# An expert loop rebuilt: whole-row weight chunks, the down projection one block late, and 64-slot blocks multiplied in two passes

## The chip, the cores and the metric

The kernel runs on one core of one Trainium2 chip. The metric is device time in microseconds (us); the median over the runs of one kernel is given, and a profile shows one execution of it. TensorE (PE in the profile) multiplies, VectorE (DVE) and ScalarE (ACT) do elementwise work, GpSimd (POOL) issues the indexed DMAs, and SyncE (SP) issues the weight loads.

## The reference

One layer of an encoder, f32, 512 tokens of width 1024: a token mixer (windowed attention and a recurrent branch), then a mixture of experts, in which 32 experts serve the 4 best experts of each token. The change touches only the second part:

```python
logits = (xf @ w_router + b_router).astype(jnp.float32)
top_val, top_idx = lax.top_k(logits, TOP_K)          # 4 of 32
top_w = jax.nn.softmax(top_val, axis=-1)
...
gu = xb @ w_e1[e] + b_e1[e]                          # xb: tokens of expert e, w_e1[e]: 1024 x 2048
gate = jnp.minimum(gu[:, :D_EXPERT], SWIGLU_LIMIT)
up = jnp.clip(gu[:, D_EXPERT:], -SWIGLU_LIMIT, SWIGLU_LIMIT)
act = (up + 1) * (gate * jax.nn.sigmoid(SWIGLU_ALPHA * gate))
return act @ w_e2[e] + b_e2[e]                       # w_e2[e]: 1024 x 1024
...
y = jnp.einsum('tkd,tk->td', yrows[dest_by_assign], top_w)
```

With the inputs that the reference draws, the router gives the experts, sorted, 155, 123, 121, 116, 101, 94, 91, 90, 90, 87, 73, 68, 68, 67, 65, 62, 54, 54, 52, 50, 45, 44, 40, 36, 35, 30, 29, 27, 26, 24, 17 and 14 tokens (expert 0 has 101). One expert has more than 128.

## The kernel before

The mixer comes first (some 600 us), then routing (residual, second norm, router, ranks and tables of slots, lines 1256 to 1355), then the expert loop, then a tail that combines the four expert outputs of each token.

Everything is f32, and each f32 product is made of three passes of a rounded type (fp32r): with x = x_hi + x_lo and w = w_hi + w_lo, the passes are x_hi·w_hi, x_hi·w_lo and x_lo·w_hi (`PARTS`). So each weight chunk must be split on the chip after it has landed: ACT copies `raw` to `hi` in the rounded type (`hi_w`, line 890), and DVE subtracts, `lo = raw - hi`, in place (`lo_w`, line 1360). A chunk is 1 MB, 128 partitions x 2048 words. There are 12 `raw`/`lo` slots (`MS`) and 4 `hi` slots (`HS`): the `hi` copy of a chunk waits until PE has used the chunk four places before it.

The expert loop takes one block of up to 128 token slots per turn, in the order of the experts, and then further blocks for experts with more than 128 tokens: 32 + 1 = 33 blocks here. A block uses 12 chunks. Chunks 0 to 7 hold the up projection (a chunk is 512 rows x 512 columns of `w_e1`: two chunks for a half of the gate columns, two for the half of the up columns that goes with it, twice), chunks 8 to 11 the down projection (256 rows of `w_e2` each). PE's turn for one block, in order: 8 up chunks (a bias product ahead of each pair, 12 products of 128x128 by 128x512 per chunk), with the transposes of the activations (`turn_a`) worked in between, then 4 down chunks (12 products each, two bias products), with the transposes of the next block's tokens (`turn_x`) in between. Around it, ACT makes the `hi` parts of the turned tokens and activations (`hi_x`, `hi_a`), the sigmoid in two halves of 512 columns, and the copy of the result to `ysb`; DVE makes the `lo` parts (`lo_x`, `lo_a`), the clipped products of the activation in two halves (`glu_gate`, `glu_up`), and the selector of the bias row (`sel`). Each engine runs its instructions in the order written and waits on semaphores: `chunk_used` counts the chunks that PE has finished, `split_done` those that DVE has split.

POOL gathers the next block's tokens from a copy in HBM and scatters `ysb` to `yk_d`, with small ordering instructions (`tick`, line 612) between. SP loads each chunk of the next expert as soon as PE has used the chunk in its slot. The bias of the down projection is added by two products a block.

Of the kernel before, what the change touches and what calls it, by code (L numbers as in the profile page):

```python
# [13 lines left out]
ALU = mybir.AluOpType  # L14
# [32 lines left out]
MS = 12  # L47
HS = 4
# [64 lines left out]
W_MIX = len(WEIGHTS)  # L113

# [40 lines left out]
def hybrid_block(nc, a, out):  # L155
    with ExitStack() as ctx:
# [111 lines left out]
        route = z("route", [P, 40, NE], F32, 98)  # L268

        xg = z("xg", [P, D], F32, 64)  # L270
        xT = [z(f"xT{i}", [P, KT, P], F32R, 68 + 4 * i) for i in range(2)]
        sg, gmin, ucl = (z(n, [P, 512], F32, 76 + 2 * i) for i, n in enumerate(("sg", "gmin", "ucl")))
        act_h = z("act_h", [P, 2, 512], F32, 82)
        aT = [z(f"aT{i}", [P, KT, P], F32R, 86 + 4 * i) for i in range(2)]
        ysb = z("ysb", [P, D], F32, 94)
        sel = z("sel", [3 * NE, P], BF16, 116)
        onehot = z("onehot", [3 * NE, NE], BF16, 117)
# [4 lines left out]
        x2t = [z(f"x2t{i}", [P, 2, D], F32, (98, 118)[i]) for i in range(2)]  # L282
# [84 lines left out]
        n_rms = sem("n_rms")  # L367
        xe_in = sem("xe_in")
# [16 lines left out]
        over_done = sem("over_done")  # L385
# [8 lines left out]
        sg_done = sem("sg_done")  # L394
        glu_done = sem("glu_done")
        aT_ps = sem("aT_ps")
# [8 lines left out]
        x2t_in = sem("x2t_in")  # L405
        comb_done = sem("comb_done")
# [56 lines left out]
        def expert_src(e, i):  # L463

            if i < 8:
                half, what, kk = i // 4, (i // 2) % 2, i % 2
                c0 = what * DE + half * 512
                return w_e1[0, e, kk * 512:(kk + 1) * 512, c0:c0 + 512].rearrange("o (k p) n -> p (o k) n", p=P)
            r0 = (i - 8) * 256  # L470
            return w_e2[0, e, r0:r0 + 256, :].rearrange("o (k p) n -> p (o k) n", p=P)

        def expert_dst(i):
            return raw[i][:, :].rearrange("p (k n) -> p k n", k=4 if i < 8 else 2)
# [14 lines left out]
        def _(sp):  # L489
# [14 lines left out]

            sp.wait_ge(chunk_used, W_BA)
            for i in list(range(RS, 8)) + list(range(RS)) + list(range(8, MS)):
                if i < RS:
                    slot_free(sp, last_use[i])
                elif i == 8:
                    sp.wait_ge(chunk_used, W_MIX)  # L510
                sp.dma_start(expert_dst(i), expert_src(bass.DynSlice(0, 1), i)).then_inc(chunk_in[i], 16)

            sp.wait_ge(over_done, 1)
            sp.wait_ge(x2_out, 16)
            sp.wait_ge(xg_in, 16)
# [3 lines left out]
            def load_expert(e, b):  # L519
                for i in range(MS):  # L520
                    sp.wait_ge(chunk_used, b * MS + (W_MIX - MS + i + 1))
                    sp.dma_start(expert_dst(i), expert_src(bass.DynSlice(e, 1), i)).then_inc(chunk_in[i], 16)

            with sp.Fori(1, N_FIRST) as b:
                load_expert(b, b)

            sp.wait_ge(over_done, 1)
            n_last = sp.value_load(over_i[0:1, N_LAST + 1:N_LAST + 2], min_val=1, max_val=N_LAST)
            with sp.Fori(0, N_LAST) as t:
                with sp.If(n_last > t):  # L530
                    e = sp.value_load(over_i[0:1, bass.DynSlice(t, 1)], min_val=0, max_val=NE - 1)
                    load_expert(e, t + N_FIRST)
# [3 lines left out]
            sp.wait_ge(y_out, n_last * 16 + 16 * N_FIRST)  # L536
# [9 lines left out]
        def _(pool):  # L546
# [38 lines left out]

            pool.wait_ge(tab_done, 1)
# [5 lines left out]
            def gather(at):  # L592

                g.tensor_copy(idx_now[:, 0:1], tok_i[:, at:at + 1]).then_inc(idx_done, 1)

            def gather_dma():
                pool.indirect_dma_start(out=xg[:, :], out_offset=None, in_=h2_d[:, :],  # L597
                                        in_offset=bass.IndirectOffsetOnAxis(ap=idx_now[:, 0:1].bitcast(U32), axis=0),
                                        bounds_check=SEQ - 1, oob_is_err=False).then_inc(xg_in, 16)

            def scatter_dma():
                pool.indirect_dma_start(out=yk_d[:, :], out_offset=bass.IndirectOffsetOnAxis(  # L602
                    ap=idx_now[:, 1:2].bitcast(U32), axis=0), in_=ysb[:, :], in_offset=None,
                                        bounds_check=SEQ * TOPK - 1, oob_is_err=False).then_inc(y_out, 16)

            gather(0)
            pool.wait_ge(idx_done, 1)
            gather_dma()

            def tick(n):  # L610

                return g.tensor_tensor(ticks[:, n:n + 1], eps[:, :], eps[:, :], ALU.add)  # L612

            def iteration(b, first=False):

                pool.wait_ge(xT_ps, b * 2 + 2)
                pool.wait_ge(xg_in, b * 16 + 16)
                g.tensor_copy(idx_now[:, 0:1], tok_i[:, bass.DynSlice(b + 1, 1)]).then_inc(idx_done, 1)  # L618
                pool.wait_ge(idx_done, b * 2 + 2)
                tick(0)  # L620
                gather_dma()
                if not first:
                    pool.wait_ge(y_out, b * 16)
                tick(2).then_inc(ysb_free, 1)
                g.tensor_copy(idx_now[:, 1:2], asg_i[:, bass.DynSlice(b, 1)]).then_inc(idx_done, 1)  # L625
                pool.wait_ge(idx_done, b * 2 + 3)
                pool.wait_ge(y_done, b + 2)
                tick(1)
                scatter_dma()

            iteration(0, first=True)
            with pool.Fori(1, N_FIRST) as b:
                iteration(b)
            pool.wait_ge(over_done, 1)
            n_last = pool.value_load(over_i[0:1, N_LAST + 1:N_LAST + 2], min_val=1, max_val=N_LAST)
            with pool.Fori(0, N_LAST) as t:
                with pool.If(n_last > t):
                    iteration(t + N_FIRST)
# [3 lines left out]
        def _(act):  # L642
# [1167 lines left out]
```

## Time and profile before

| what | value |
|---|---|
| median of 3 runs | 1910.46 us (1909.6 to 1911.0) |
| span of the profiled execution, first to last instruction | 1906.3 us |
| PE, DVE, ACT, POOL busy, share of the span | 92%, 83%, 64%, 24% |
| DMA moved in the execution | 519.73 MB, mean 273 GB/s |
| expert weight chunks loaded | 396 of 1 MB |

The profile gives no time of its own for the profiled execution beside the span; the median of the runs is 4.2 us above that span, which is what lies around it. Shares are means over stages with different limits: the expert loop takes the larger part of the span and has to be read from its own stretch of time.

### The profile page before, as it was taken

The numbers are of one execution on the slowest core, as the hardware profiler recorded it, in microseconds if no ns is written. First come the engines' busy times: TensorE is split into PE (matmuls) and PEld (weight loads), VectorE is DVE, ScalarE is ACT, GpSimd is POOL, SyncE is SP. The second block draws the span as 40 slices with busy tenths as digits, with TensorE's granted clock in tenths as the row PEclk, the third lists the DMA queues.
The fourth block names the chain that finished last, engine by engine and source line by source line (L and its number), as shares of the span: only waits on it lengthen the run. The fifth ranks groups of instructions, "written<-read, shape, count | busy, mean of one in ns | idle before, by whom it ended". The sixth has DMA issues, their size and how long they took to land.

```text
span 1906.3 us, 23822 instructions
## 1 busy us (share of the span) xinstructions
PE 1750.2 (92%) x7923; PEld 1393.8 (73%) x7923; DVE 1579.9 (83%) x1491; ACT 1227.0 (64%) x1188; POOL 465.7 (24%) x276
## 2 busy tenths in 40 slices
PE   2899999989896599999999999999999999999990
PEld 2667677867675577887887787787787787887780
DVE  5778755765447689999999999999999999999996
ACT  2256832456422277788788788778778778778761
POOL 0400000100000014234234235225324324324430
PEclk9899999999997599999999999999999999999995
DMA  7434155121155289999999999999999999999945
GB/s 309 129 133 137 47 171 198 62 67 67 45 193 215 78 323 377 371 366 371 367 358 360 366 356 371 367 358 359 363 364 366 365 361 370 363 353 355 364 141 222
DMA packets 232936, 519.73 MB, mean 273 GB/s; under 512 B 18370, under 2 KB 51490, under 8 KB 229282
## 3 DMA queue, kind: packets, MB, share of 16 engines
q1 hardware_dynamic: 217194, 491.21, 71.4%
q0 software_dynamic: 10384, 17.24, 2.5%
q10 hardware_dynamic: 5320, 10.80, 1.6%
q8 instruction: 22, 0.36, 0.1%
q14 instruction: 16, 0.13, 0.0%
HBM read 513.94 MB, written 23.59 MB: 282 GB/s over the span
## 4 chain that ended last, share of the span: by engine, by line
issue 46%; PE 20%; POOL 16%; DVE 8%; ACT 6%; DMA 3%; POOLq 1%; ACTq 0%; DVEq 0%; SPq 0%
PE ps L1478 9%; POOL ticks L612 5%; POOL idx_now L625 4%; POOL idx_now L618 3%; PE ps L1663 2%; PE ps L1678 2%; POOL xg L597 2%; POOL yk_d L602 2%; PE ps L1746 1%; DMA xt<-x_dram 1%; PE ps L1592 1%; ACT hi L672 1%; PE ps L1545 1%; ACT prob L793 1%; DVE acc L966 1%
## 5 line engine op out<-in xcount | busy, mean ns | idle before, releaser
L1360 DVE TENSOR_TENSOR lo<-raw,hi 128x2048 fp32r<-128x2048 f32 x396 | 891.3, 2285 | 57.9 <-ACT hi L890 57.8
L890 ACT ACTIVATE hi<-raw 128x2048 fp32r<-128x2048 f32 x396 | 733.6, 1912 | 29.0 <-PE ps L1746 28.6
L1746 PE MATMUL ps<-hi,xT 128*128 128x512 f32 x2112 | 697.5, 404 | 0.0
L1746 PEld LDWEIGHTS ps<-hi,xT 128*128 128x128 f32 x2112 | 399.3, 189 | 79.3
L1746 PE MATMUL ps<-lo,xT 128*128 128x512 f32 x1056 | 412.5, 391 | 0.0
L612 POOL TENSOR_TENSOR ticks<-eps 128x1 f32<-128x1 f32 x99 | 170.7, 1724 | 755.0 <-ACT ysb L920 751.4
L1765 PE MATMUL ps<-hi,aT 128*128 128x512 f32 x1056 | 355.0, 402 | 0.0
L1478 PE MATMUL ps<-hT,hi 128*128 128x512 f32 x720 | 237.6, 404 | 16.6 <-DVE qbd L1169 8.1
L1765 PEld LDWEIGHTS ps<-hi,aT 128*128 128x128 f32 x1056 | 198.5, 188 | 43.0
L1746 PEld LDWEIGHTS ps<-lo,xT 128*128 128x128 f32 x1056 | 199.4, 189 | 39.5
L1765 PE MATMUL ps<-lo,aT 128*128 128x512 f32 x528 | 206.1, 390 | 0.0
L1478 PEld LDWEIGHTS ps<-hT,hi 128*128 128x128 f32 x720 | 136.9, 190 | 54.3 <-issue 15.7
L900 ACT ACTIVATE aT<-ps 128x512 fp32r<-128x512 f32 x66 | 39.6, 600 | 180.9 <-PE ps L1721 180.9
L1478 PE MATMUL ps<-hT,lo 128*128 128x512 f32 x360 | 141.4, 393 | 0.0
L672 ACT ACTIVATE hi<-raw 128x2048 fp32r<-128x2048 f32 (+1 forms) x39 | 69.4, 1780 | 95.2 <-DMA raw<-w_in_dram 39.6
L981 DVE TENSOR_TENSOR lo<-raw,hi 128x2048 fp32r<-128x2048 f32 (+1 forms) x39 | 83.0, 2127 | 57.3 <-ACT hi L672 57.3
L1765 PEld LDWEIGHTS ps<-lo,aT 128*128 128x128 f32 x528 | 99.5, 189 | 18.1
L597 POOL DMA_INDIRECT xg<-h_d,idx_now x34 | 92.9, 2732 | 7.0 <-issue 6.2
L1478 PEld LDWEIGHTS ps<-hT,lo 128*128 128x128 f32 x360 | 68.5, 190 | 17.3 <-issue 3.8
L589 POOL MEMSET xg<- 128x1024 f32 x1 | 1.0, 1000 | 317.1 <-DVE tok_i L1342 317.1
L885 ACT ACTIVATE xT<-ps 128x512 fp32r<-128x512 f32 x68 | 37.0, 596 | 63.6 <-PE ps L1716 63.6
L1725 PE MATMUL ps<-bpart,sel 96*128 96x512 bf16 x198 | 71.7, 389 | 3.1 <-DVE xT L1365 3.1
(271 smaller groups left out, 2056.4 us busy)
## 6 DMA issues: line engine op xcount, KB each, us to landing
raw<-w_e_dram SPq DMA_DIRECT2D x396, 1024.0 KB, 6.4
raw<-w_ada_dram SPq DMA_DIRECT2D x24, 1024.0 KB, 7.5
raw<-w_in_dram SPq DMA_DIRECT2D x15, 1024.0 KB, 6.1
raw<-w_merge_gate_dram SPq DMA_DIRECT2D x8, 1024.0 KB, 5.4
yk<-yk_d SPq DMA_DIRECT2D x4, 2048.0 KB, 14.5
raw<-w_branch_rnn_dram SPq DMA_DIRECT2D x8, 640.0 KB, 4.4
raw<-w_branch_attn_dram SPq DMA_DIRECT2D x4, 1024.0 KB, 4.9
raw<-w_out_dram SPq DMA_DIRECT2D x4, 1024.0 KB, 4.8
```

The costliest lines, as they stand in the source:

```text
L597: pool.indirect_dma_start(out=xg[:, :], out_offset=None, in_=h2_d[:, :], in_offset=bass.IndirectOffsetOnAxis(ap=idx_now[:, 0:1].bitcast(U3 ...
L612: return g.tensor_tensor(ticks[:, n:n + 1], eps[:, :], eps[:, :], ALU.add)
L618: g.tensor_copy(idx_now[:, 0:1], tok_i[:, bass.DynSlice(b + 1, 1)]).then_inc(idx_done, 1)
L625: g.tensor_copy(idx_now[:, 1:2], asg_i[:, bass.DynSlice(b, 1)]).then_inc(idx_done, 1)
L672: s.activation(hi[hi_slot(w)][:, 0:c], raw[n % RS][:, 0:c], ACT.Copy).then_inc(hi_done, 1)
L890: s.activation(hi[i % HS][:, :], raw[i][:, :], ACT.Copy).then_inc(hi_done, 1)
L981: v.tensor_tensor(lo[n % RS][:, 0:c], r[:, 0:c], hi[hi_slot(ww)][:, 0:c].bitcast(F32), ALU.subtract).then_inc(split_done, 1)
L1360: v.tensor_tensor(lo[i][:, :], raw[i][:, :], hi[i % HS][:, :].bitcast(F32), ALU.subtract).then_inc(split_done, 1)
L1478: last = mm(ps[:, bank, :], wk[:, k, c0:c0 + P], acts[xa][:, k0 + k, :], start=start and k == 0 and q == 0, stop=stop and k == kn - 1 and ...
L1725: mm(ps[:, bank, :], sel[:, :], bpart[:, c0:c0 + 512], start=True, stop=False)
L1746: last = mm(ps[:, bank, :], xT[xa][:, 4 * kk + k, :], wk[wa][:, k, :], start=False, stop=kk == 1 and k == 3 and q == 2)
L1765: last = mm(ps[:, 4 + h, :], aT[xa][:, 2 * (i - 8) + k, :], wk[wa][:, k, h * 512:(h + 1) * 512], start=False, stop=i == MS - 1 and k == 1 ...
```

## The change

1. **Whole-row chunks.** An up chunk is now 128 rows x 2048 columns of `w_e1` (8 KB of one row to each partition), so each of the 8 up chunks feeds all four PSUM banks of the up projection, and no bank is complete before the eighth chunk. A down chunk is 256 rows with two rows side by side in a partition.
2. **Down projection one block late.** The turn of block b is the 8 up chunks of block b and then the 4 down chunks of block b-1. The activation of block b (sigmoid and clips, now over 1024 columns at once) is computed during those down chunks.
3. **Experts sorted by count** (expert 0 first) into places: the 16 larger ones take the even places and 128 slots (A blocks, `CAP_A`), the 16 smaller ones the odd places and 64 slots (B blocks, `CAP_B`); tokens beyond that go to further blocks of 64 slots. With the counts above that is 16 A blocks, 16 B blocks and one further block (155 - 128 = 27 tokens). The places are computed on DVE from the counts, and SP reads the expert's number from a table for each load.
4. **Two passes for B blocks.** The stationary tile of a B block holds x_hi of 64 slots in columns 0 to 63 and x_lo in columns 64 to 127, so w_hi and w_lo pass once each: 8 products per chunk in place of 12. The upper 64 partitions of the result then have to be added to the lower ones: ACT copies them to `low`, and PE adds them with a product by a shifted identity `down` (`fold_up`, 4 products, and `fold_y`, 2 products).
5. **Around it.** The down bias leaves the loop: it is added in the tail as a product of the dense routing weights with `b_e2`. A first sigmoid stands ahead of the loop. The loop over blocks runs over pairs (one A and one B block). `x2t` is loaded after the loop.

```diff
+CAP_A, CAP_B = 128, 64
...
+            if i < M1:
+                return w_e1[0, e, i * P:(i + 1) * P, :].rearrange("o p n -> p (o n)")
...
+            def iteration_a(b):                      # ACT
+                hi_ws(b, 0, 4)
+                hi_a(b, CAP_B)
+                act.wait_ge(chunk_used, b(MS, UP0))
+                y_copy(b, 2, CAP_A)
+                hi_ws(b, 4, 7)
+                hi_x(b, CAP_B)
+                hi_ws(b, 7, 11)
+                up_complete(b)
+                sigmoid(b, CAP_A)
+                hi_w(b, 11)
...
+            def glu_clip(b, cap):                    # DVE
+                v.tensor_scalar(act_h[0:cap, :]..., ps[0:cap, 2:4, :], LIMIT, -LIMIT, ALU.min, ALU.max).then_inc(glu_read, 1)
+                dve.wait_ge(sg_done, b(1, 1))
+                v.tensor_scalar(gmin[0:cap, :]..., ps[0:cap, 0:2, :], LIMIT, None, ALU.min).then_inc(glu_read, 1)
...
+            def iteration_a(b):                      # DVE
+                lo_ws(b, 0, 4)
+                lo_a(b, CAP_B)
+                lo_ws(b, 4, 7)
+                lo_x(b, CAP_B)
+                lo_ws(b, 7, 9)
+                select(b, CAP_B)
+                lo_w(b, 9)
+                dve.wait_ge(chunk_used, b(MS, UP0 + M1))
+                glu_clip(b, CAP_A)
+                lo_w(b, 10)
+                glu_out(b, CAP_A)
+                lo_w(b, 11)
+
+            def iteration_b(b, nb, before, after, late=False):
+                lo_ws(b, 0, 5)
+                lo_a(b, before)
+                lo_ws(b, 5, 8)
+                if not late:
+                    lo_x(b, after)
+                lo_w(b, 8)
+                select(b, after)
+                lo_ws(b, 9, 11)
+                if late:
+                    lo_x(b, after)
+                dve.wait_ge(low_used, nb(1, 0))
+                glu_clip(b, CAP_B)
+                lo_w(b, 11)
+                glu_out(b, CAP_B)
...
+            def iteration_a(b):                      # PE
+                up_start(b)
+                for i in range(M1):
+                    split(b, i)
+                    up_chunk(i, CAP_A)
+                    if i == 1:
+                        turn_a(b)
+                    if i == 4:
+                        pe.wait_ge(aT_done, b(1, 0))
+                        turn_x(b(16, 32))
+                down_start(b)
+                for i in range(M1, MS):
+                    split(b, i)
+                    down_chunk(i, CAP_B)
+
+            def iteration_b(b, nb, y=True, late=False, over=False, first=False):
+                up_start(b)
+                for i in range(M1):
+                    split(b, i)
+                    up_chunk(i, CAP_B)
+                    if i == 1:
+                        turn_a(b)
+                    if i == 4 and y:
+                        fold_y(nb, 1)
+                    if i == (M1 - 1 if late else 5):
+                        pe.wait_ge(aT_done, b(1, 0))
+                        turn_x(b(16, 32))
+                down_start(b, first)
+                for i in range(M1, MS):
+                    split(b, i)
+                    down_chunk(i, CAP_B if over else CAP_A)
+                    if i == M1 + 1:
+                        fold_up(nb)
```

The engine names behind three of the `def` lines are added here; the rest is the diff's text, with two long access patterns cut. On ACT a B block's turn is: `hi` 0 to 3, `y_low`, `hi` 4, `hi_a`, `hi` 5 and 6, `y_copy`, `hi` 7, `hi_x`, `hi` 8 to 10, the two copies of `up_low`, `hi` 11, and after `fold_up` the sigmoid. After the loop stand the turn of the further block and one more down projection, that of the further block itself, with its own split, fold and copy. In the routing stage DVE gets the sorting steps (each pair of counts compared, 1024 words wide), two `lo` passes of block 0 ahead of the table of slots, two behind it, and then the table of the order.

## Rows read from the trace of the kernel before

**Rows 1.** Windows: width, busy time (instructions) of PE, PEld, DVE, ACT, POOL, clock, DMA share, GB/s.
```profile
800.00:1200.00 400.00, 400.00 (x1844) 320.02 (x1843) 380.20 (x278) 319.55 (x235) 143.37 (x77) 1.00 1.00 365
```

**Rows 2.** The copies to `ysb`, one a block, from 800 to 1800 us.
```profile
L920 ACT ACTIVATE ysb<-ps x28: 1027/1027/1027, 816.9 to 1789.8; 128x1024 f32<-128x1024 f32 x28
```

**Rows 3.** Timeline of PE in one block: start, duration, tiles.
```profile
1201.28 0.39 PE L1765 MATMUL ps<-lo,aT 128*128 128x512 f32 x1
...
1204.00 0.39 PE L1765 MATMUL ps<-lo,aT 128*128 128x512 f32 x1
...
1206.30 1.07 PE L1716 MATMUL ps<-ident,xg 128*128 128x128 f32 x8
1207.12 0.48 PE L1765 MATMUL ps<-hi,aT 128*128 128x512 f32 x1
1207.43 0.39 PE L1765 MATMUL ps<-lo,aT 128*128 128x512 f32 x1
```

**Rows 4.** Timeline of DVE in the loop, and idle time before a row with its releaser.
```profile
1195.24 2.28 DVE L1360 TENSOR_TENSOR lo<-raw,hi 128x2048 fp32r<-128x2048 f32 x1
1197.44 0.68 DVE L1371 TENSOR_TENSOR aT<-ps,aT 128x512 fp32r<-128x512 f32 x1
1198.90 2.29 DVE L1360 TENSOR_TENSOR lo<-raw,hi 128x2048 fp32r<-128x2048 f32 x1 [0.78 <-ACT hi L890]
...
1201.83 0.69 DVE L1381 SCALAR_TENSOR_TENSOR gmin<-sg,gmin 128x512 f32<-128x512 f32 x1
1202.44 0.69 DVE L1386 TENSOR_SCALAR ucl<-ps 128x512 f32<-128x512 f32 x1
```

**Rows 5.** Timeline of DVE: operations over 1024 words, in routing and in the tail.
```profile
599.62 1.28 DVE L1264 SCALAR_TENSOR_TENSOR mixed<-ps,ssq,gate_m 128x1024 f32<-128x1024 f32 x1
600.94 1.23 DVE L1266 TENSOR_TENSOR x<-x,mixed 128x1024 f32<-128x1024 f32 x1
...
1873.74 0.75 DVE L1437 TENSOR_SCALAR comb<-yk,topw 128x1024 f32<-128x1024 f32 x1 [14.97 <-DMA yk<-yk_d]
```

**Rows 6.** Timeline of ACT in the loop.
```profile
1221.19 1.28 ACT L896 ACT_TABLE_LOAD   x1
1222.49 0.60 ACT L896 ACTIVATE sg<-ps 128x512 f32<-128x512 f32 x1
1222.98 3.71 ACT L890 ACTIVATE hi<-raw 128x2048 fp32r<-128x2048 f32 x2
1227.23 1.92 ACT L890 ACTIVATE hi<-raw 128x2048 fp32r<-128x2048 f32 x1 [0.54 <-PE ps L1746]
```

**Rows 7.** Timeline of DVE in routing, from the ranks to the table of slots.
```profile
642.87 0.19 DVE L1309 COPY route<-ps 128x32 f32<-128x32 f32 x1 [5.74 <-PE ps L1705]
...
645.45 0.29 DVE L1321 TENSOR_TENSOR route<-route 128x128 f32<-128x128 f32 x1
...
657.71 0.21 DVE L1339 TENSOR_SCALAR tabf<-ps 128x49 f32<-128x49 f32 x1 [0.99 <-PE ps L1709]
```

**Rows 8.** Timelines: the loop's first product on PE, its last copy on ACT.
```profile
670.24 0.61 PE L1725 MATMUL ps<-bpart,sel 96*128 96x512 bf16 x1 [3.11 <-DVE xT L1365]
...
1861.47 1.02 ACT L920 ACTIVATE ysb<-ps 128x1024 f32<-128x1024 f32 x1 [4.86 <-PE ps L1765]
```

**Rows 9.** Timelines of POOL and DVE around 1830 us.
```profile
1826.98 9.03 POOL L612 TENSOR_TENSOR ticks<-eps 128x1 f32<-128x1 f32 x1 [17.75 <-ACT ysb L920]
...
1822.66 13.29 DVE L1360 TENSOR_TENSOR lo<-raw,hi 128x2048 fp32r<-128x2048 f32 x6
```

**Rows 10.** Windows of 10 us and less, columns as in the first group.
```profile
10.00:20.00 10.00, 0.00 (x0) 0.00 (x0) 8.68 (x6) 0.00 (x0) 0.00 (x0) 1.00 1.01 419
...
455.00:460.00 5.00, 3.33 (x14) 2.28 (x15) 1.78 (x8) 4.77 (x14) 0.00 (x0) 1.00 0.12 36
...
495.00:500.00 5.00, 2.04 (x9) 0.97 (x9) 3.02 (x8) 4.46 (x16) 0.00 (x0) 1.00 0.47 159
500.00:505.00 5.00, 3.81 (x8) 1.16 (x6) 1.75 (x5) 2.45 (x6) 0.00 (x0) 0.66 0.00 0
```

More of the change, by code:

```diff
@@ L631, in _, with gather @@
[L631 to L638, printed above, removed]
+            def gather(b, ahead, cap, n_idx):
+                pool.wait_ge(xT_ps, b(1, ahead))
+                pool.wait_ge(xg_in, b(16, 16 * ahead))
+                g.tensor_copy(idx_now[:, 0:1], tok_i[:, bass.DynSlice(b(1, ahead), 1)]).then_inc(idx_done, 1)
+                pool.wait_ge(idx_done, n_idx)
+                tick(0)
+                gather_dma(cap)
@@ new lines, in up_low, with y_low, y_copy @@
+            def up_low():
+                for h in (0, 2):
+                    s.activation(low[CAP_B:P, h:h + 2, :], ps[CAP_B:P, h:h + 2, :], ACT.Copy).then_inc(low_in, 1)
+            def y_low():
+                s.activation(low[CAP_B:P, 0:2, :], ps[CAP_B:P, 4:6, :], ACT.Copy).then_inc(ylow_in, 1)
+            def y_copy(b, back, cap):
+                act.wait_ge(ysb_free, b(1, 1 - back))
+                s.activation(ysb[0:cap, :].rearrange("p (h n) -> p h n", h=2), ps[0:cap, 4:6, :], ACT.Copy).then_inc(y_done, 1)
@@ new lines, in iteration_b @@
+            def iteration_b(b, nb, y=True, more_b=False):
+                hi_ws(b, 0, 4)
+                if y:
+                    act.wait_ge(chunk_used, b(MS, UP0))
+                    y_low()
+                hi_w(b, 4)
+                hi_a(b, CAP_A)
+                hi_ws(b, 5, 7)
+                if y:
+                    act.wait_ge(ylow_used, nb(1, -1))
+                    y_copy(b, 2, CAP_B)
+                hi_w(b, 7)
+                if not more_b:
+                    hi_x(b, CAP_A)
+                hi_ws(b, 8, 11)
+                up_complete(b)
+                up_low()
+                if more_b:
+                    hi_x(b, CAP_B)
+                hi_w(b, 11)
+                act.wait_ge(low_used, nb(1, 0))
+                sigmoid(b, CAP_B)
@@ new lines, in iteration_over @@
+            def iteration_over(b, nb):
+                hi_ws(b, 0, 4)
+                hi_a(b, CAP_B)
+                hi_ws(b, 4, 11)
+                up_complete(b)
+                up_low()
+                hi_x(b, CAP_B)
+                hi_w(b, 11)
+                act.wait_ge(low_used, nb(1, 0))
+                sigmoid(b, CAP_B)
+                down_complete(b)
+                y_low()
+                act.wait_ge(ylow_used, nb(1, -1))
+                y_copy(b, 1, CAP_B)
+            turned = ps[:, 6:8, :].rearrange("p b (k n) -> p (b k) n", n=P)
@@ new lines, in split, with up_start, down_start, fold_up @@
+            def split(b, i):
+                pe.wait_ge(split_done, b(MS, UP0 + i + 1))
+            def up_start(b):
+                pe.wait_ge(sel_done, b(1, 1))
+                pe.wait_ge(xT_done, b(1, 1))
+                pe.wait_ge(glu_read, b(2, 0))
+                pe.wait_ge(sg_done, b(1, 0))
+            def down_start(b, first=False):
+                pe.wait_ge(aT_done, b(1, 0))
+                if not first:
+                    pe.wait_ge(y_done, b(1, -1))
+            def fold_up(nb):
+                pe.wait_ge(low_in, nb(2, 0))
+                for q in range(4):
+                    last = mm(ps[:, q, :], down[:, :], low[:, q, :], start=False, stop=True, skip_group_check=True)
+                last.then_inc(low_used, 1)
@@ new lines, in _ @@
+            iteration_a(At(LAST - 1))
+            iteration_b(At(LAST), At(NE // 2), late=True)
+            n_over = pe.value_load(order_i[0:1, OVER_AT:OVER_AT + 1], min_val=0, max_val=N_OVER)
+            with pe.Fori(0, N_OVER) as t:
+                with pe.If(n_over > t):
+                    iteration_b(At(NE, t), At(NE // 2 + 1, t), y=False, late=True, over=True)
+                    fold_y(At(NE // 2, t), 0)
+            b = At(NE, n_over)
+            turn_a(b)
+            down_start(b)
```

660 lines of the change are left out of this document (384 added, 276 removed).

## The prediction, made before the changed kernel was run

> **What bounds the kernel now.** I read the windows of the expert loop first. Over 400 us PE is busy for all of it at full clock, DVE for 95%, ACT for 80%, and the DMA share is 1.00 at 365 GB/s [rows 1]. The copies to `ysb` give the period: 27 steps from 816.9 to 1789.8, 36.03 us a block [rows 2]. PE's own work makes that up. Twelve products lie between two rows of its timeline, 2.72 us, so 0.227 each; eight transposes take 0.91 [rows 3]. A block has 150 products and 16 transposes: 34.0 + 1.8 = 35.9. So PE sets the pace. But DVE has only 1.7 us a block to spare, and its order of work is what the change rearranges.
>
> DVE's prices: a `lo` pass 2.20 from start to start, a 512-word operation 0.61 [rows 4]. That is 0.605 + 1.04 ns for each word above 512, so 1.14 us for 1024 words; where an operation waits for the one before, 1.31 (the row over 1024 words: 1.28, next start 1.32 later) [rows 5]. A result is seen 0.08 us after the slot ends. ACT's prices: a `hi` pass 1.91 and the next 0.1 earlier, a 512-word operation 0.5, a 1024-word one 0.95 [rows 6, 8]. ACT starts some 0.2 us after PE's last product of a chunk.
>
> **Work removed.** Per pair (one A, one B block) PE has 96 + 32 + 64 + 48 products, 8 of bias, 6 of folding and 32 transposes: 254 x 0.227 + 3.65 = 61.3 us against 72.06 now. DVE keeps its 24 `lo` passes (52.8); the activation over 1024 words costs 2 x (1.14 + 1.14 + 1.31 + 1.2) = 9.6, `lo_a` and `lo_x` 2 x 1.14 + 2 x 0.61, `sel` 0.3: 66 us, against 68.6 now. ACT loses the two table loads of a block if one table serves throughout, but it has room anyway. Weights moved stay at 33 blocks of 12 MB; below I keep DMA out of the sum.
>
> So neither engine needs 72 us. What decides is whether they can overlap, and they look ahead by four chunks at most, because there are four `hi` slots. An A block's up chunk costs PE 2.72 against 2.20 on DVE; a B block's costs 1.81 against 2.20, and a B down chunk likewise 1.81. PE limits one part of the pair, DVE the rest, and each idles in the other's part.
>
> **One pair, walked through in order.** Start where DVE begins the clips of an A block.
> - *DVE, first leg.* Clips 1.14 + 1.14, `lo` 10 2.20, product and output 1.31 + 1.20, `lo` 11 2.20: 9.2. PE needs 3.6 us for chunks 8 and 9 and then waits for `lo` 10 and 11.
> - *DVE, second leg, the B block.* `lo` 0 to 4 11.0, `lo_a` 1.14, `lo` 5 to 7 6.6, `lo_x` 1.14, `lo` 8, `sel`, `lo` 9 and 10 6.73: 26.6, and about 0.4 of waits for `hi` 7 (behind `y_copy` on ACT) and `hi` 8 (behind `hi_x`). PE, at 1.81 a chunk, waits for each `lo`.
> - *The fold.* From `lo` 8 on, PE does two chunks of 12 and `fold_up`, 28 x 0.227 = 6.4, plus 0.2; DVE does `sel` and two passes, 4.5. DVE waits 2.1 for `low_used`. Nothing can go ahead of it in its queue: `lo` 11 and the next block's passes are behind.
> - *DVE, last leg.* Clips 2.28, `lo` 11 2.20, output 2.5, `lo` 0 of the next A block 2.29: 9.3. Sum from the clips: 9.2 + 27.0 + 2.1 + 9.3 = 47.6.
> - *PE, the A block.* It could not start before that `lo` 0. Bias, five chunks, `turn_a` and `turn_x`: 64 x 0.227 + 1.83 = 16.35. Chunk 4 is 0.5 late: its `hi` slot is free early, but on ACT `hi` 4 stands behind `hi_a`, which waits for `turn_a`, and `y_copy`. Then `hi_x` (0.2 + 0.5), `hi` 7 behind it 1.9, `lo` 7, 8, `sel`, 9 6.7: 26.2 until the next clips. By then PE has finished the up projection (25.2), so this ACT order, not PE, is last.
>
> Period 47.6 + 26.2 = 73.8 us a pair, against 72.06. The bounds: with no wait at all, but the order as it is, 45.1 + 24.75 = 69.85; if DVE were never held up, 66. I take 73.8 because each wait in it follows from an order in the code and rows of the loop.
>
> Costed at nothing: the two down-bias products, gone from PE, where DVE is the limit in those parts (without that cover 0.45 a block); gather and scatter. POOL's small operations can wait for a run of `lo` passes to end (a `tick` of 9.03 us beside six passes [rows 9]); after the change the run is six passes too, and by my walk `ysb` is free some 14 us before ACT wants it. The Trainium skill (SBUF — State Buffer, Who interferes with whom) says that a VectorE operation with two SBUF inputs and a GpSimd read exclude each other for a whole instruction; the 9.03 us row agrees, and by that rule the cover is those 14 us.
>
> **Start.** From the ranks to the first product 27.4 us pass now [rows 7, 8]. Added on DVE: two passes over 1024 words of counts (2.6), some ten 32-word steps at 0.22 and seven 128-word ones at 0.32 (4.4, [rows 7]): about 6.6 with the chain. Two `lo` passes of 4.4 ahead of the table, where DVE idled 0.99 [rows 7]: 3.4. Behind the table, POOL's clearing of `xg` waits up to 4.4 for two more passes, and the order table (five passes over 1024 words, 6.5) delays the first `lo_x`: 4.5. Sum 14.5, between 10 and 19. First product at 684.7.
>
> **Sum.** A block's up projection 24.5 + 1.9 for the slow clock at its start: 711.1. Its activation 5.0, then the rest of a pair (73.8 - 9.2): A2's clips at 780.7. Fourteen periods: 1813.9. On to the further block's first `lo`, 45.3: 1859.2. Its turn up to its activation 34 (smaller `lo_a`, a shorter fold wait): 1893.2. Then what was hidden and now stands alone: fold and copy of block 31, `turn_a`, `hi_a`, `lo_a`, four `lo` passes, last chunk, `y_low`, `fold_y`, copy: 18.6. Last copy ends at 1911.8, now 1862.5 [rows 8]: +49.3. In the tail the first operation of each of four combines reads PSUM, 1.28 for 0.75 [rows 5]: +2. The bias products of the tail run while `yk` is read (14.97 us of idle DVE [rows 5]). Span 1906.3 + 51.3 = 1957.6, plus the 4.2 around it (this execution's 1906.3 against the median 1910.46): **1962 us**.
>
> **Rivals.**
> - *The waits vanish, faster.* Sixteen B parts without 2.5 and fifteen A parts without 1.45 take off 62: 1900. If DVE is never held up, 15.5 x 7.8 = 120 off: 1842. It decides below 70.5 a pair (51.3 / 15.5 = 3.3 less than 73.8). For it: DVE shows only short idle times now, 0.78 behind a `hi` [rows 4]. Against: `lo` 0 of an A block is 47.6 us behind the clips in one engine's queue, and 24.5 us of PE work come after it. Chance 0.17, with 0.13 on the faster side.
> - *TensorE's clock falls in the parts where PE waits, slower.* Granted clock stayed 1.00 in a stretch with PE busy 3.33 of 5 us, and fell to 0.66 on average after one with 2.04 of 5 [rows 10]. In the first leg PE is busy 7.3 of some 11 us, so I expect full clock. At half clock B chunks take 3.6 for 1.81 and PE limits the B part too: some 8 us a pair, 2085. Chance 0.04. The Trainium skill (TensorE: Matmul & The Clock Gate, HAM oscillation) warns that gaps in PE's work bring the slower clock back, burst after burst; by that rule this case would be likelier than I make it.
> - *DMA or gathers come late.* In the B part chunks are used every 2.2 us, 476 GB/s, above the 365 now [rows 1]; a stretch of 8 KB rows ran at 419 [rows 10]. Twelve slots cover the burst, since the mean is 24 MB in 73.8 us, 341 GB/s. If the new shape gave under 330, 76 a pair: 1996. Chance 0.07.
> - *A table load stays in the pair loop* (1.28 each [rows 6]): at most 0.4 a pair, 1968, inside the forecast.
>
> **Numbers.** Forecast as walked 0.72, its own range 1925 to 1985 (all slower but for 0.03 of it, which I split 0.02 same and 0.01 faster). Where the waits vanish, 0.13 is faster, and in 0.04 start and end eat the gain. DMA and clock, 0.11, are slower. Runs differ by 0.04% here, and about 0.2% is what a measurement can tell from no change. Faster 0.14, same 0.06, slower 0.80. The range 1895 to 1990 leaves out the fully overlapped case and the two slow rivals.
>
> **What would show it.** Right: PE busy well under 100% in the loop, with idle time in front of products released by `lo`; DVE idle before the B clips some 2 us, released by the fold; the copies to `ysb` two blocks apart by about 74 us; `lo` passes still 2.2 apart; the last copy some 18 us after the last activation. Wrong: a pair under 70.5 us, DVE busy over 95%, PE idle only in B parts. A granted clock under 1.00 or chunks that land late would name the rivals.

## The result and the profile after

The changed kernel takes **2009.97 us** (median of 4 runs, 2007.64 to 2010.12) against 1910.03 for the kernel before on the same chip: a ratio of **1.0522 [1.0509, 1.0535]**. It is 5.2% slower. The forecast was 1962 us, slower by 2.7%, with a range that ended at 1990. The direction came as forecast and the loss is nearly twice as large.

The windows of the expert loop, with the columns of [rows 1]:

```profile
800.00:1200.00 400.00, 345.18 (x1523) 269.81 (x1522) 354.27 (x205) 290.50 (x190) 74.59 (x77) 0.98 0.92 355
1200.00:1700.00 500.00, 432.61 (x1908) 338.08 (x1907) 443.12 (x253) 355.23 (x232) 84.98 (x91) 0.98 0.90 345
```

PE falls from 100% busy to 86%, and DVE from 95% to 89%. No engine is full any more, and the DMA share is down to 0.92 and 0.90: nothing sets the pace by its amount of work. So one has to read who waits for whom. Here is one pair on DVE's timeline, from the clips of a B block through an A turn to the middle of the next B turn:

```profile
1194.26 1.22 DVE L1577 TENSOR_SCALAR act_h<-ps 64x1024 f32<-64x1024 f32 x1 [2.20 <-PE ps L1994]
...
1201.12 8.88 DVE L1554 TENSOR_TENSOR lo<-raw,hi 128x2048 fp32r<-128x2048 f32 x4
1211.57 0.69 DVE L1569 TENSOR_TENSOR aT<-ps,aT 128x512 fp32r<-128x512 f32 x1 [1.58 <-ACT aT L985]
1214.29 6.70 DVE L1554 TENSOR_TENSOR lo<-raw,hi 128x2048 fp32r<-128x2048 f32 x3 [2.03 <-ACT hi L971]
1221.20 0.69 DVE L1564 TENSOR_TENSOR xT<-ps,xT 128x512 fp32r<-128x512 f32 x1 [0.21 <-ACT xT L980]
1223.01 4.49 DVE L1554 TENSOR_TENSOR lo<-raw,hi 128x2048 fp32r<-128x2048 f32 x2 [1.11 <-ACT hi L971]
...
1229.72 1.21 DVE L1577 TENSOR_SCALAR act_h<-ps 128x1024 f32<-128x1024 f32 x1
...
1251.02 4.49 DVE L1554 TENSOR_TENSOR lo<-raw,hi 128x2048 fp32r<-128x2048 f32 x2
1256.94 2.29 DVE L1554 TENSOR_TENSOR lo<-raw,hi 128x2048 fp32r<-128x2048 f32 x1 [1.43 <-ACT hi L971]
```

Two stretches are as the forecast's walk had them. The wait for the fold, in the first row, is 2.20 (2.1 in the walk). And from the end of `lo` 0 of the A turn (the first of the four passes in the second row, ended at 1203.4) to the A clips (1229.72) pass 26.3 (26.2 in the walk). But the wait for `hi` 7 of the B turn, at 1256.94, is 1.43 where the walk had about 0.2. What makes `hi` 7 late stands on PE's timeline at the end of the A turn:

```profile
1234.32 0.74 PE L1969 MATMUL ps<-hi,aT 128*128 128x512 f32 x2 [1.98 <-DVE lo L1554]
...
1238.92 0.73 PE L1969 MATMUL ps<-hi,aT 128*128 128x512 f32 x2 [2.46 <-DVE lo L1554]
1239.49 1.01 PE L1969 MATMUL ps<-lo,aT 128*128 128x512 f32 x2
1240.30 1.05 PE L1969 MATMUL ps<-hi,aT 128*128 128x512 f32 x2
1241.15 1.05 PE L1969 MATMUL ps<-lo,aT 128*128 128x512 f32 x2
1242.01 1.50 PE L1956 MATMUL ps<-bpart,sel 96*128 96x512 bf16 x4
```

PE waits for `lo` 10 (1.98) and `lo` 11 (2.46), and then two products take 1.05 instead of 0.62. The windows say why: the granted clock, the column before the last two, is 0.50 there, the lower of the two levels.

```profile
1237.50:1240.00 2.50, 1.08 (x4) 0.90 (x5) 2.50 (x2) 0.90 (x1) 0.00 (x0) 0.90 1.01 423
1240.00:1242.50 2.50, 2.50 (x8) 1.41 (x7) 2.50 (x2) 0.26 (x1) 0.00 (x0) 0.50 0.42 177
1242.50:1245.00 2.50, 2.50 (x12) 1.78 (x11) 2.50 (x2) 2.48 (x2) 0.00 (x0) 0.91 0.65 161
```

So PE enters the B turn late: its first product with `hi` 0 starts 13.4 us after the A clips, and 12.1 us after them in the run below in which the clock stays up. From there the delay goes on to `fold_y` on PE, to `y_copy` on ACT, which waits for it, to `hi` 7 behind that on ACT, and to `lo` 7 on DVE, the last row of DVE's timeline above. First PE's row, then ACT's:

```profile
1253.43 0.62 PE L2001 MATMUL ps<-low,down 128*128 128x512 f32 x2
```
```profile
1254.08 1.03 ACT L1005 ACTIVATE ysb<-ps 64x1024 f32<-64x1024 f32 x1 [1.29 <-PE ps L2001]
1255.01 1.90 ACT L971 ACTIVATE hi<-raw 128x2048 fp32r<-128x2048 f32 x1
```

The copies to `ysb`, which answer to [rows 2] and [rows 8], and two timelines of the end, PE first and then DVE:

```profile
L1005 ACT ACTIVATE ysb<-ps x33: 1017/1022/1027, 762.1 to 1959.2; 64x1024 f32<-64x1024 f32 x17, 128x1024 f32<-128x1024 f32 x16
```
```profile
1920.40 0.73 PE L2001 MATMUL ps<-low,down 128*128 128x512 f32 x2 [1.11 <-ACT low L1000]
1940.19 1.98 PE L1948 MATMUL ps<-ident,act_h 128*128 128x128 f32 x8 [19.05 <-issue]
```
```profile
1875.14 1.22 DVE L1586 SCALAR_TENSOR_TENSOR act_h<-act_h,gmin 64x1024 f32<-64x1024 f32 x1
1881.76 8.90 DVE L1554 TENSOR_TENSOR lo<-raw,hi 128x2048 fp32r<-128x2048 f32 x4 [5.41 <-ACT hi L971]
1894.11 2.29 DVE L1554 TENSOR_TENSOR lo<-raw,hi 128x2048 fp32r<-128x2048 f32 x1 [3.45 <-ACT hi L971]
...
1916.98 1.22 DVE L1586 SCALAR_TENSOR_TENSOR act_h<-act_h,gmin 64x1024 f32<-64x1024 f32 x1
```

Between the loop over further blocks and the last turn PE is idle for 19.05 us, and nothing that the profile shows releases it ("issue"). Against the forecast's own milestones, in us of the span:

| step | forecast | measured | difference |
|---|---|---|---|
| A2's clips | 780.7 | 780.44 | -0.3 |
| 14 pairs, to A30's clips | 14 x 73.8, to 1813.9 | 14 x 75.0, to 1830.47 | +16.8 |
| to the further block's first `lo` | 45.3 | 51.3, at 1881.76 | +6.0 |
| its turn, to its activation | 34.0 | 36.4, at 1918.2 | +2.4 |
| activation to the end of the last copy | 18.6 | 42.0, at 1960.2 | +23.4 |
| tail | 45.8 | 45.7, span 2005.9 | -0.1 |

These make up the 48.3 us between the two spans, 2005.9 and 1957.6. The experiments take the four positive terms one by one, and then try to win them back. "A pair" below is the mean distance of the A clips from A4 to A30, 75.08 us in the changed kernel; the kernel before has 72.06 for two blocks. "Less" and "more" are against the changed kernel's 2009.97 where no other kernel is named. The runs were made on several chips, on which the kernel before took 1908.2 to 1910.0, so such a difference is known to some 2 us.

### The profile page after: what moved, and what is told of

It reads as the page before. It is cut to its first block, busy times and chain, and to the rows that moved or that the text cites. A ratio compares the mean times of both kernels' runs of the same rounds, so it can differ in the third digit from the quotient of the medians.

```text
span 2005.9 us, 21977 instructions
## 1 busy us (share of the span) xinstructions
PE 1649.6 (82%) x7163; PEld 1287.9 (64%) x7163; DVE 1553.1 (77%) x1306; ACT 1175.7 (59%) x1078; POOL 251.7 (13%) x282
## 4 chain that ended last, share of the span: by engine, by line
PE 45%; DVE 28%; issue 12%; ACT 11%; DMA 3%; DVEq 0%; POOL 0%; ACTq 0%; POOLq 0%
PE ps L1959 15%; DVE lo L1554 15%; PE ps L1701 9%; PE ps L1969 7%; ACT hi L971 5%; PE ps L1886 2%; PE ps L1901 2%; PE ps L1956 2%; DVE gmin L1584 2%; PE ps L1948 1%; DVE gmin L1579 1%; DVE act_h L1577 1%; ACT hi L757 1%; PE ps L1940 1%; DMA xt<-x_dram 1%
## 5 line engine op out<-in xcount | busy, mean ns | idle before, releaser
L1959 PE MATMUL ps<-hi,xT 128*128 128x512 f32 x1568 | 430.0, 403 | 17.4 <-DVE lo L1554 17.3
L1969 PE MATMUL ps<-hi,aT 128*128 128x512 f32 x784 | 246.9, 414 | 123.4 <-DVE lo L1554 123.4
L1959 PEld LDWEIGHTS ps<-hi,xT 128*128 128x128 f32 x1568 | 289.8, 190 | 91.0 <-DVE lo L1554 32.3
L1959 PE MATMUL ps<-lo,xT 128*128 128x512 f32 x1056 | 284.3, 391 | 0.0
L1969 PEld LDWEIGHTS ps<-hi,aT 128*128 128x128 f32 x784 | 148.5, 196 | 179.1 <-DVE lo L1554 148.2
L648 POOL TENSOR_TENSOR ticks<-eps 128x1 f32<-128x1 f32 x100 | 79.0, 790 | 852.2 <-ACT ysb L1005 810.2
L1956 PE MATMUL ps<-bpart,sel 96*128 96x512 bf16 x132 | 42.9, 458 | 40.0 <-DVE lo L1554 36.3
L1128 DVE SCALAR_TENSOR_TENSOR acc<-raw,scol,acc 128x2048 f32<-128x2048 f32 x24 | 56.4, 2348 | 18.8 <-DMA raw<-w_ada_dram 14.6
L1577 DVE TENSOR_SCALAR act_h<-ps 64x1024 f32<-64x1024 f32 (+1 forms) x33 | 40.1, 1215 | 39.0 <-PE ps L1994 35.6
L1569 DVE TENSOR_TENSOR aT<-ps,aT 128x512 fp32r<-128x512 f32 (+1 forms) x33 | 31.3, 948 | 48.4 <-ACT aT L985 48.4
```

The lines of the kernel that those rows point to most:

```text
L1128: v.scalar_tensor_tensor(out=acc[part][:, :], in0=raw[n % RS][:, :], scalar=scol[:, k:k + 1], in1=acc[part][:, :], op0=ALU.mult, op1=ALU.a ...
L1577: v.tensor_scalar(act_h[0:cap, :].rearrange("p (h n) -> p h n", h=2), ps[0:cap, 2:4, :], LIMIT, -LIMIT, ALU.min, ALU.max).then_inc(glu_rea ...
L1956: mm(ps[:, q, :], sel[cap // CAP_A - 1][:, :], bpart[:, q * 512:(q + 1) * 512], start=True, stop=False, skip_group_check=True)
L1959: last = mm(ps[:, q, :], x_[:, i, xa:xa + P], w[:, q * 512:(q + 1) * 512], start=False, stop=i == M1 - 1, skip_group_check=True)
L1969: last = mm(ps[:, 4 + h, :], aT[:, k, xa:xa + P] if cap == CAP_A else aT[:, k, 0:P], w[:, kk * DE + h * 512:kk * DE + (h + 1) * 512], star ...
```

## The experiments

**The end: empty turns.** The loop over further blocks has a turn for each of the 27 that could exist; one exists, so 26 turns find nothing to do.

```diff
-N_OVER = 27
+N_OVER = 3
```

> The loop over further blocks gets 3 turns in place of 27; one is taken, as before. Theory (empty turns): PE goes through 26 empty turns in 19.05 us (0.73 each) before it may turn the last block's activations, and nothing covers it; 24 turns fewer bring 17.6 us, so about 1992, and PE's idle stretch between the last fold and turn_a falls from 19 to about 2 us. Rival (the wait there is one for data, the activations or the result's copy, and the empty turns lie beside it): 2010, and the idle stretch stays.

Measured 1989.9 us, 1.0423 [1.0402, 1.0445]: 20.1 less. On PE's timeline the gap shrinks from 19.05 to 1.20:

```profile
1921.93 0.73 PE L2001 MATMUL ps<-low,down 128*128 128x512 f32 x2 [1.11 <-ACT low L1000]
1923.86 1.98 PE L1948 MATMUL ps<-ident,act_h 128*128 128x128 f32 x8 [1.20 <-issue]
```

So 24 empty turns cost 17.85, 0.74 us each. With 3 turns the kernel serves only inputs with at most three further blocks. From the further block's activation (1919.7) to the end of the last copy (1942.7) there are now 23.0; the forecast had 18.6.

**The end: order on ScalarE.** In the changed kernel ACT's copy of block 31's result stands ahead of `hi` 0 of the further block, and waits 8.22 us for PE's last down chunk:

```profile
1878.67 1.02 ACT L1005 ACTIVATE ysb<-ps 128x1024 f32<-128x1024 f32 x1 [8.22 <-PE ps L1969]
```

```diff
             def iteration_over(b, nb):
-                hi_ws(b, 0, 4)
+                hi_ws(b, 0, 3)
+                down_complete(At(LAST))
+                y_copy(At(LAST), 1, CAP_A)
+                hi_w(b, 3)
...
-            down_complete(At(LAST))
-            y_copy(At(LAST), 1, CAP_A)
```

> The changed kernel with one edit: ScalarE's copy of block 31's result stands behind hi 2 of the further block instead of ahead of hi 0 (right for exactly one further block, as this input has). Theory (the 8.2 us for which ScalarE waits there hold up the further block's first chunks by about 6 us, and these end on the path): 5-6 us faster, 2004-2005. Rival (the further block's weights or PE set its start): no change, 2010.

Measured 2001.65 us (5 runs, 1996.5 to 2005.26), 1.0487 [1.0472, 1.0501]: 8.3 less by the medians, where 5 to 6 were expected; these runs differ among themselves by more than that. DVE's timeline shows both waits shorter:

```profile
1872.47 1.22 DVE L1587 SCALAR_TENSOR_TENSOR act_h<-act_h,gmin 64x1024 f32<-64x1024 f32 x1
1873.73 8.89 DVE L1555 TENSOR_TENSOR lo<-raw,hi 128x2048 fp32r<-128x2048 f32 x4
1884.20 2.29 DVE L1555 TENSOR_TENSOR lo<-raw,hi 128x2048 fp32r<-128x2048 f32 x1 [1.57 <-ACT hi L971]
```

The 5.41 in front of the first `lo` is gone, and 3.45 became 1.57. With A30's clips at 1827.79 the two stretches are now 45.9 and 34.5, where the forecast had 45.3 and 34.0 and the changed kernel 51.3 and 36.4. This is 7.3 less.

**The pair: the clock.** PE turns the identity into a free PSUM bank, 12 times behind chunk 9 and 12 times behind chunk 10 of every A turn; this adds work and no data.

```diff
                     down_chunk(i, CAP_B)
+                    if i in (M1 + 1, M1 + 2):
+                        if i == M1 + 1:
+                            pe.wait_ge(xT_done, b(1, 2))
+                        for k in range(12):
+                            nc.tensor.transpose(ps[:, 6, 0:P], ident[:, :], ident[:, :])
```

> In an A turn PE does 12 transposes of the identity, 1.4 us, in each of the two gaps in which it waits for the split of down chunks 10 and 11; nothing reads them. Theory (the granted clock falls to its lower level at the end of those gaps and PE enters the B turn some 1.5 us late): granted clock back to 1.00 there, hi 7 of the B turn no longer late by 1.4 us, the pair falls by 1.0 to 1.3 us: 1990 to 1995. Rival (the late hi 7 comes from the order on ACT alone): 2010, or some us more for the added work.

Measured 1992.27 us, 1.0443 [1.0419, 1.0466]: 17.7 less. A pair takes 73.95, close to the forecast's 73.8. PE now waits 0.67 and 1.18 in those places; the windows keep a granted clock of 1.00, and on DVE's timeline the wait for `hi` 7 is the walk's 0.2:

```profile
1231.00:1233.50 2.50, 1.32 (x10) 1.04 (x9) 2.50 (x2) 1.51 (x1) 0.00 (x0) 1.00 1.02 429
1233.50:1236.00 2.50, 2.42 (x13) 1.41 (x11) 2.50 (x2) 0.81 (x1) 0.00 (x0) 1.00 0.86 347
```
```profile
1249.71 2.35 DVE L1554 TENSOR_TENSOR lo<-raw,hi 128x2048 fp32r<-128x2048 f32 x1 [0.18 <-ACT hi L971]
```

**The pair: is it one chain in DVE's queue?** Two spare passes over 1024 words, 2.3 us, go into DVE's queue, once in the B turn behind `lo` 3 and once in the A turn behind `lo` 3.

```diff
+        spare = [z("spare0", [P, D], F32, 104), gate_m]
...
+                for s_ in spare:
+                    v.tensor_tensor(s_[:, :], gate_f[:, :], gate_f[:, :], ALU.max)
```

> In a B turn DVE gets two more operations over 1024 words (1.14 us each, into tiles that nothing reads) between lo 3 and lo 4. Theory (DVE's queue is the chain through the B turn): all 2.3 us are on the path, 15.5 times: about 2045. Rival (PE's work or the transfers set the pair and DVE has slack): within 8 us of 2010.

> The same two operations in an A turn, between lo 3 and lo_a, where DVE waits 1.6 and 2.0 us for ACT. Theory (PE sets the A turn): nothing, 2010 within 5 us. Rival (DVE's sum of work sets the pair): 2045, as in the B turn.

In the A turn: 2008.82 us, 1.0522 [1.0503, 1.0542], a pair 75.09. The 2.3 us cost nothing: of DVE's waits for ACT the 1.58 is gone and the 2.03 is 1.42, and the A clips still come 26.3 behind `lo` 0, when PE and ACT let them. In the B turn: 2025.07 us, 1.0614 [1.0597, 1.0632], a pair 76.27, 1.19 more. This is half of what the chain was said to give. The row for `lo` 7 tells where the other half went:

```profile
1194.19 2.29 DVE L1556 TENSOR_TENSOR lo<-raw,hi 128x2048 fp32r<-128x2048 f32 x1 [0.33 <-ACT hi L973]
```

The wait of 1.43 has become 0.33: it took up 1.10 of the 2.3. Left over is 1.2, the measured growth. So DVE's queue is the chain through the B turn, but for the stretch up to `lo` 7 it has a second strand beside it: PE, `fold_y` and ACT, late by the slow clock.

**The fold.** `fold_up` goes behind down chunk 8 instead of 9, so that DVE's clips don't wait for a further chunk.

```diff
-                    if i == M1 + 1:
+                    if i == M1:
                         fold_up(nb)
```

> fold_up stands behind down chunk 8 in place of chunk 9. Theory (one chain through DVE's queue sets the pair): DVE no longer waits 2.2 us for the fold in a B turn, ACT's copies come just in time, and the pair falls by 1.8 to 2.2 us from 75.1: 15.5 pairs, 28 to 34 us, so 1976 to 1982. Rival (PE's work or another engine sets the pair, the wait on DVE is slack): within 5 us of 2010.

Measured 1966.7 us, 1.0298 [1.0277, 1.0319]: 43 less, more than the 28 to 34 expected. A pair takes 72.59, 2.49 less, which is the fold's 2.20 and a little more that was not followed up. In the two profiled executions 34.0 us come off between the clips of A2 and A30, and 3.7 between these and the further block's first `lo`. Another 2.2 us lie ahead of A0's clips, where the edit changes nothing. The clips stand in DVE's timeline without a wait in front of them:

```profile
1250.17 1.21 DVE L1577 TENSOR_SCALAR act_h<-ps 64x1024 f32<-64x1024 f32 x1
```

**The order of `hi` 7.** In the A turn, `hi` 7 goes ahead of `hi_x` on ACT, and `lo` 7 ahead of `lo_x` on DVE.

```diff
-                hi_ws(b, 4, 7)
+                hi_ws(b, 4, 8)
                 hi_x(b, CAP_B)
-                hi_ws(b, 7, 11)
+                hi_ws(b, 8, 11)
```

> In an A turn ACT makes hi 7 ahead of hi_x and DVE lo 7 ahead of lo_x; ACT waits 2.7 us for turn_x there while hi 7's slot is long free. Theory (DVE reaches the A clips about 1 us after PE has finished the up projection, since hi 7 stands behind hi_x): the clips start with the end of the up projection, the pair falls by 0.8 to 1.0: 1994 to 1998. Rival (PE sets the end of the A turn, so the order on ACT and DVE is slack): 2010.

Measured 1984.12 us, 1.0399 [1.0382, 1.0417]: 26 less, more than the 12 to 16 of the theory. Pairs take either 73.0 or 74.1. Here are PE's last wait and the clock in one pair, and in the next:

```profile
1155.44 0.73 PE L1969 MATMUL ps<-hi,aT 128*128 128x512 f32 x2 [2.48 <-DVE lo L1554]
...
1228.47 0.73 PE L1969 MATMUL ps<-hi,aT 128*128 128x512 f32 x2 [2.49 <-DVE lo L1554]
```
```profile
1156.00:1158.50 2.50, 2.40 (x12) 1.44 (x10) 2.50 (x2) 0.91 (x1) 0.00 (x0) 1.00 1.01 426
...
1229.00:1231.50 2.50, 2.50 (x8) 1.58 (x8) 2.50 (x2) 0.00 (x0) 0.00 (x0) 0.55 1.01 423
```

The edit itself saves 0.96 a pair: the A clips come 25.4 behind `lo` 0 instead of 26.3, and now wait 0.46 for PE, which is last there. The rest is the clock: PE's wait before chunk 10 fell from 1.98 to 1.02, and the clock then fell in some pairs only. The window at this place, from 9.8 to 12.3 us behind the A clips, shows it for all fourteen pairs from A2 on. In six the granted clock is 1.00, and these pairs take 72.97 to 73.03; in eight it is 0.50 to 0.68, and these take 74.06 to 74.17. So each fall costs 1.1 us, in one and the same kernel.

**The weights' rows alone.** The kernel before, with weights read in whole rows (chunks hold other rows, so the values differ):

```diff
-                return w_e1[0, e, kk * 512:(kk + 1) * 512, c0:c0 + 512].rearrange("o (k p) n -> p (o k) n", p=P)
+                return w_e1[0, e, i * P:(i + 1) * P, :].rearrange("o p (k n) -> p (o k) n", k=4)
...
-            return w_e2[0, e, r0:r0 + 256, :].rearrange("o (k p) n -> p (o k) n", p=P)
+            return w_e2[0, e, r0:r0 + 256, :].rearrange("o (p k) n -> p (o k) n", k=2)
```

> The kernel before, with the chunks of the expert weights read as whole rows (8 KB to a partition) and everything else as it was; the products then take other elements of the weights, so the values are not the reference's. Theory (PE sets the pace, transfers are hidden): 1910, within 3 us, and the DMA share of the loop falls below 1.00. Rival (the shape of the transfers is worth something by itself, or costs): more than 4 us off 1910.

Measured 1909.36 us, 1.0004 [0.9994, 1.0014]: no difference, as forecast. The DMA share falls from 1.00 [rows 1] to 0.96 at the same rate:

```profile
800.00:1200.00 400.00, 400.00 (x1843) 320.04 (x1842) 380.12 (x278) 319.60 (x235) 139.47 (x77) 1.00 0.96 364
```

**All together.** The five edits in one kernel: three loop turns, the end's order, the filler, the early fold, `hi` 7 first.

> Five edits together: 3 turns for further blocks, fold_up behind chunk 8, the transposes that fill PE's gaps, hi 7 ahead of hi_x, and the copy of block 31's result on ACT behind hi 2 of the further block in place of ahead of hi 0 (written for exactly one further block, which these inputs have). Theory (separate waits on one chain, so they add): 20 + 43 + 18 + 14 + 5 less than 2010, 1910; with the pair at about 70.5 us. Rival (one takes the place of another): above 1930.

Measured 1925.31 us, 1.0087 [1.007, 1.0103]. The gains don't add up: it lies between the theory's 1910 and the rival's 1930. A pair takes 71.37; one by one the edits took off 2.49, 1.13 and 1.39, which would make 70.07. The part of the last gain that is the clock, 0.43, is in the 1.13 too. Another 0.50 is a new wait of DVE in the B clips, for ACT's sigmoid:

```profile
1244.91 1.22 DVE L1580 TENSOR_SCALAR gmin<-ps 64x1024 f32<-64x1024 f32 x1 [0.50 <-ACT sg L991]
```

The remaining 0.4 was not traced. The A clips still wait 0.46 for PE, so the pair is a ring of two parts: DVE's queue from the A clips to `lo` 0 of the next A turn, then PE's A block up to the next A clips.

**Two steps that follow from the ring.** PE turns the activation ahead of up chunk 0 of an A turn, in a gap that it has there anyway, and DVE makes its `lo` part two chunks sooner (not in the cut below); then `lo` 10 goes ahead of the A clips, into DVE's slack; then the filler is taken out again.

```diff
             def iteration_a(b):
                 up_start(b)
+                turn_a(b)
...
-                    if i == 1:
-                        turn_a(b)
```
```diff
-                lo_w(b, 9)
+                lo_ws(b, 9, 11)
                 dve.wait_ge(chunk_used, b(MS, UP0 + M1))
                 glu_clip(b, CAP_A)
-                lo_w(b, 10)
                 glu_out(b, CAP_A)
```

> All of all_five, and in an A turn PE turns the activation ahead of up chunk 0 instead of behind chunk 1, and DVE makes that activation's lo part behind lo 1 instead of lo 3. In all_five DVE waits 1.58 us for the activation and 2.03 us for the hi of the chunk behind it in every A turn, 3.6 us a pair; the A clips still wait 0.46 us for PE's products. Theory (the pair is one ring: DVE's queue from the A clips to lo 0, then PE through the A block's eight up chunks): DVE's two waits go, but only turn and a 0.25 us wait leave PE's leg, so a pair falls by about 1.1 us of 71.4 and the time from 1925 to 1905-1911. Rival (DVE's queue as a whole sets the pair, as its 93 per cent busy would have it): all 3.6 us come off 15 pairs, time 1870-1880.

> turn_first, and lo 10 ahead of the A clips instead of behind them, so that it lies in DVE's slack beside PE's leg. Theory: 2.2 us leave the ring, a pair falls to about 68 us, 33 us less than turn_first: 1872-1880. Rival 1 (the DMA queues are the next bound: 25.2 MB a pair need 370 GB/s at 68 us, and all_five moved 367 at a busy share of 0.94): 10-20 us less than turn_first. Rival 2 (DVE's queue as a whole): no change, since DVE's work is the same.

> turn_lo10 without the 24 identity turns a pair in PE's gaps. Theory: with lo 10 ahead of the clips PE's gap before chunk 10 is closed and that before chunk 11 is short, so the granted clock stays up without filler, and the time is that of turn_lo10 within 4 us. Rival (the clock falls in the gap before chunk 11 as in the changed kernel): 10-20 us slower than turn_lo10, with a granted clock near 0.5 in that stretch.

The first gives 1899.59 us, 0.9947 [0.9932, 0.9962], a pair 69.80. This is 1.57 less than all five, where the theory said 1.1 and the rival 3.6. Neither wait of 1.58 and 2.03 is left on DVE's timeline, and most of what they freed stands again in other waits: 1.15 at the A clips, and 1.11 for a `hi`.

```profile
1188.19 2.29 DVE L1555 TENSOR_TENSOR lo<-raw,hi 128x2048 fp32r<-128x2048 f32 x1 [1.11 <-ACT hi L971]
1193.93 1.22 DVE L1578 TENSOR_SCALAR act_h<-ps 128x1024 f32<-128x1024 f32 x1 [1.15 <-PE ps L1960]
```

The second gives **1891.58 us, 0.9906 [0.9891, 0.9922]**, a pair 69.16: 8 less, not the 33 expected, and below even the first rival's 10 to 20. The wait of 1.15 is used up, and over the loop DVE is busy for 866.64 of 900 us, 96%, as the window shows. PE is at 95% and the DMA share at 0.96, so the window alone does not name the bound. But no wait of PE, DVE or ACT in the loop ends with a transfer, which speaks against the first rival. DVE's waits of 0.3 us and more are for ACT, 1.11 and 0.38 for a `hi` and 0.52 for the sigmoid.

```profile
800.00:1700.00 900.00, 856.09 (x4040) 686.13 (x4038) 866.64 (x495) 712.00 (x457) 359.11 (x183) 1.00 0.96 379
```

Without the filler it is 1895.57 us, 0.9923 [0.9907, 0.9938], 4 slower, at the edge of what the theory allowed. Its reason does not hold, though: the clock does fall in some pairs. Pairs vary between 69.15 and 70.77: PE waits 3.2 for `lo` 11 in each, and behind that wait two products take 0.73 in one pair and 1.22 in the next, as PE's timeline shows.

```profile
1202.35 0.73 PE L1969 MATMUL ps<-hi,aT 128*128 128x512 f32 x2 [3.16 <-DVE lo L1555]
...
1272.04 1.22 PE L1969 MATMUL ps<-hi,aT 128*128 128x512 f32 x2 [3.17 <-DVE lo L1555]
```

The kernels of this section and of the one before take over the 3 loop turns and the order of the end, so they serve only inputs with exactly one further block, as these have; the kernel before serves any. The two edits are worth 17.85 and 7.3 us above. An estimate from these: with both taken back, 1891.58 becomes some 1917, above the kernel before. This was not run.

## Why the forecast was too low

- **The mechanism was right.** The pair is a ring: DVE's queue from the A clips to `lo` 0 of the next A block, then PE through the A block. Spare work of 2.3 us on DVE costs 1.2 in the first part and nothing in the second; the fold's wait was 2.20 for 2.1, PE's part 26.3 for 26.2, and without the fold's wait a pair falls by 2.49. That ACT's order and not PE ends the second part holds too: with `hi` 7 ahead it ends 0.96 sooner.
- **The start was right**: the first product came at 683.57 for 684.7, A2's clips 0.3 us early. That this is so close is partly luck: in seven executions with the same start A0's clips stand between 705.1 and 710.4. The terms for counts (2.6) and steps (4.4) make 7.0 and not 6.6, which changes nothing here. The tail's +2 was +1.9. The sigmoid needs no table load any more, as forecast, and in the loop only POOL's ordering instructions wait for a transfer.
- **The step that failed most** is "then what was hidden and now stands alone: ... 18.6". It measured 42.0. The list put at nothing that PE runs 26 empty turns of the loop between the further block and the last turn. Taking 24 of them away gave 19 of the 23.4 back. The kernel before ends its last block inside the loop, so no work of PE stands behind empty turns there.
- **The second is "so I expect full clock"** in the first leg. The busy share of [rows 10] was a poor guide: in the changed kernel PE waits twice, for 1.98 and 2.46 us, and the granted clock falls to 0.50. The rival's mechanism was real, its size was not: slow for some 3 us of the 75, and it cost 1.1 us a pair, not 8. With the clock held up the pair is 73.95 against the forecast's 73.8, so this is nearly all of the pair's error of 17 us. The Trainium skill (TensorE: Matmul & The Clock Gate, HAM oscillation) describes gaps in PE's work that bring the slow clock back burst after burst. The trace agrees, with 0.50 in the window above, though the waits in that section's example are longer than the 1.98 and 2.46 here. The forecast set it aside too lightly.
- **The third is "45.3" and "34"** for the further block: the walk overlooked ACT's queue, where a copy that waits 8.22 us for the last down chunk stands ahead of `hi` 0. With the copy behind `hi` 2, the two stretches measured 45.9 and 34.5.
- **The rival in which the waits vanish** didn't come by itself, but its deciding point, 70.5 a pair, holds up: 71.37 is still slower than before, 69.80 is faster. The forecast's sum gives 1924 and 1900 with these two in place of 73.8; 1925.31 and 1899.59 were measured, with the 3 turns and the new order of the end.

What stays open: how 23.0 us between the last activation and the last copy divide, once the empty turns are gone, against the 18.6 of the walk. The first products there take 1.05 a pair for 0.62, and PE waits 4.81 for a `lo` pass; neither was tried by itself. Of the five parts of the change only the first, the whole rows, was run alone.

## What to carry to other kernels

When no engine is full, write the ring of waits down and find for each edit which strand it lies on: 2.3 us of spare work cost nothing in one half of this ring and 1.2 us in the other. Look at every loop with a fixed number of turns and a condition inside: its empty turns are free only while nothing comes after them on that engine. And gains measured one by one share strands; here 20 + 8 + 18 + 43 + 26 = 115 us one by one became 85 together, and two small moves that followed from the new last wait brought the time for these inputs below that of the kernel before.

## What the runs showed of the hardware

An empty turn of a counted loop with a false condition cost PE 0.74 us (17.85 us for 24).
The length of PE's last wait did not decide alone whether the clock fell: after 2.48 us it stayed at full speed, after 2.49 in the next pair it was 0.55 on average. What differed between these two pairs was not found. In the last run, without the filler, a wait of 3.16 was followed by full speed and one of 3.17 by half of it.
